# Norms, columns and gates of a hybrid attention and RWKV-7 layer moved beside other work

## The edit

- The norm of the first token block is done inside the modulation phase, on rows that come between the modulation pieces. x of that block is loaded behind the second modulation piece, and the first feed-forward weights are loaded at the end of that phase.
- The second norm of the last block and the scan columns of the last block move to the front of the window of the second scan. They were a window of their own, and the start of the next. The token shift of these columns is now a task of its own in the next window.
- The columns come in another order, values ahead of keys, and a task `Early` runs beside the shift: value transposes and the sums of squares of the keys, which `Inputs` did before.
- The gates of the own tokens are a task behind the attention, in front of the last scan. It ends with the loads of the first seven weight pieces of the own rows.
- The scan takes 0.75, 1.9 and 0.9 front steps for each of its own in the three groups, in place of 0.9 in all.

```diff
-            windows = [([first[0]], [FfnStart(k, weights, late)]),
-                       ([first[1]], [ffn[0]]),
-                       ([second[0], kept_own, project[0], shifts[0], inputs[0], scans[0], first[2]], [ffn[1]]),
-                       ([second[1], project[1], shifts[1], inputs[1], scans[1]], [ffn[2]]),
-                       ([second[2]], []),
-                       ([last_columns, inputs[2]], [last_keys]),
-                       ([scans[2], Finish(k, scans[2])], [attention])]
+            windows = [([], [FfnStart(k, weights, late)]),
+                       ([first[0]], [ffn[0]]),
+                       ([second[0], kept_own, project[0], shifts[0], inputs[0], scans[0], first[1]], [ffn[1]]),
+                       ([second[1], project[1], shifts[1], inputs[1], scans[1]], [ffn[2], second[2], last_columns]),
+                       ([shifts[2], inputs[2]], [last_keys]),
+                       ([scans[2], Finish(k, scans[2])], [attention, gates])]
...
-        return 3 if n < SETTLE else 0.9
+        return 3 if n < SETTLE else (0.75, 1.9, 0.9)[self.group.g]
...
 # modulation, SyncE
                 sp.dma_start(w[:, i % 2], k.d_w_ada[i]).then_inc(loaded[i % 2], 16)
-            load_x(sp, k, 0)
-            sp.wait_ge(k.x_loaded, XB[0])
+                if i == 1:
+                    load_x(sp, k, 0)
+            for n in range(FF_RAW):
+                weights.load(sp, n)
...
 # modulation, ScalarE
+            copy(0)
+            copy(1)
+            act.wait_ge(k.x_loaded, XB[0])
+            for kt in range(KT):
+                act.activation(squares[:, kt], x[:, kt], ACT.Square).then_inc(squared, 1)
+            copy(2)
+            act.wait_ge(inv_ready, 1)
+            act.activation(rstd[:], inv[:], ACT.Sqrt).then_inc(rstd_ready, 1)
+            copy(3)
+            act.wait_ge(gained, 2)
+            for i in range(SCALE_END, N):
+                n = KT // (N - SCALE_END)
+                for kt in range((i - SCALE_END) * n, (i - SCALE_END + 1) * n):
+                    scaled(kt)
+                copy(i)
...
+class Gates(Task):
+    LEAD, EACH = 2, KT // 2
...
+    def sp(self, sp):
...
+        sp.wait_ge(sem["na_hi"], 1)
+        for z in range(2):
+            load(z)
...
+            if t == self.length - 2:
+                sp.wait_ge(sem["proj_lo"], self.z0 + self.PIECES)
+                sp.wait_ge(sem["proj_ready"], self.o0 + self.PIECES)
+                self.prefetch(sp)
...
+    def pe(self, pe):
+        k, sem = self.k, self.k.sem
+        yield from idle(self.LEAD)
+        pe.wait_ge(sem["own_loaded"], 16 * 5)
+        pe.wait_ge(sem["na_scaled"], HEADS)
+        for z in range(self.PIECES):
+            n, part = divmod(z, 2)
+            pe.wait_ge(sem["proj_lo"], self.z0 + z + 1)
+            if n >= 2 and part == 0:
+                pe.wait_ge(sem["proj_evicted"], self.o0 + n - 1)
+            for kt in range(self.PK):
+                of = part * self.PK + kt
+                mm = three(pe, k.ps[:, 1 + n % 2], self.own_hi[:, of], self.own_lo[:, of], self.whi[:, z % 2, kt],
+                           self.wlo[:, z % 2, kt], of == 0, of == KT - 1)
+                if kt == self.PK - 1:
+                    mm.then_inc(sem["proj_ready"], 1)
+                yield
...
+class Early(Task):
+    length = 13
...
+    def pe(self, pe):
...
+        yield from idle(V_STREAMS + 1)
+        pe.wait_ge(sem["shifted"], of.s0 + V_STREAMS)
+        turned_values(0)
+        turned_values(1)
+        yield
```

More of the change, by code:

```diff
@@ L286, in _, with modulation @@
             dve.tensor_scalar(k.rest[:], k.rest[:], -1.0, 1.0, ALU.mult, ALU.add)
-def modulation(nc, k):
+def modulation(nc, k, weights):
     COLS = BANK
@@ L295, in modulation @@
     N = M_EARLY * D // COLS
+    SCALE_END = 2 * D // COLS
+    first = TOKENS[0]
+    x, hi, lo = k.x[0], k.h_hi[0], k.h_lo[0]
     with Phase(nc, "ada") as ph:
@@ L328, in _, with copy @@
                            k.par[:, c0:c0 + 2 * KT].rearrange("p (v t) -> p v t", v=2), ACT.Silu).then_inc(silu_ready, 1)
-            for i in range(N):
+            def copy(i):
                 act.wait_ge(rows_ready, i + 1)
@@ L333, in _, with scaled, piece @@
                 act.copy(rows[:, i % 2], ps[:, i % 2]).then_inc(rows_copied, 1)
+            def scaled(kt):
+                act.wait_ge(xn_ready, kt + 1)
+                if kt >= 2:
+                    act.wait_ge(lo_ready, kt - 1)
+                for to in (h[:, kt % 2], hi[:, kt]):
+                    for a, n, v in first.segs:
+                        mm = act.activation(to[:, a:a + n], xn[:, kt, a:a + n], ACT.Identity, bias=k.mod[:, kt, v:v + 1],
+                                            scale=k.gain[:, 0, v, kt:kt + 1])
+                mm.then_inc(hi_ready, 1)
+            copy(0)
[13 more added lines that the diff above has]
+                copy(i)
         @block.tensor
         def _(pe):
+            def piece(i):
+                if i >= 2:
+                    pe.wait_ge(rows_copied, i - 1)
+                pe.wait_ge(loaded[i % 2], 16 * (i // 2 + 1))
+                for kt in range(KT):
+                    mm = pe.matmul(ps[:, i % 2], sc[:, kt, :], w[:, i % 2, kt, :], start=kt == 0, stop=kt == KT - 1)
+                mm.then_inc(rows_ready, 1)
             def turn(i):
@@ L345, in _ @@
             pe.wait_ge(silu_ready, 1)
[L346 to L355, removed]
+            piece(0)
+            piece(1)
+            turn(0)
+            piece(2)
+            turn(1)
+            for kt in range(KT):
+                pe.wait_ge(squared, kt + 1)
+                mm = pe.matmul(ps[:, 4, 0:first.tn], k.ones[:], squares[:, kt], start=kt == 0, stop=kt == KT - 1)
+            mm.then_inc(summed, 1)
+            turn(2)
+            piece(3)
+            turn(3)
+            piece(4)
+            piece(5)
+            turn(4)
+            turn(5)
         @block.vector
@@ L400, with __init__ @@
 class Norm(Task):
-    def __init__(self, k, m, which, block, at, lead=0, end=SB_END):
-        self.k, self.m, self.which, self.block, self.lead = k, m, which, block, lead
+    def __init__(self, k, m, which, block, at, lead=0, end=SB_END, bank=3):
+        self.k, self.m, self.which, self.block, self.lead, self.bank = k, m, which, block, lead, bank
         tn = block.tn
@@ L1279, in dve, with __init__, act, token_values @@
         k.in_steps = c.n
+class Early(Task):
+    length = 13
+    def __init__(self, k, inputs):
+        self.k, self.of, self.group = k, inputs, inputs.group
+    def act(self, act):
+        k, sem, of, group, g, n = self.k, self.k.sem, self.of, self.group, self.group.g, self.group.n
+        def token_values(c):
+            act.wait_ge(sem["vt_ready"], of.i0 + c + 1)
+            act.copy(group.v_tok[:, c], k.ps[:, 3 + c % 2].rearrange("p (t f) -> p t f", f=P)).then_inc(sem["vt_done"], 1)
+        yield from idle(V_STREAMS + 2)
+        for i in range(HP):
+            act.wait_ge(sem["shifted"], of.s0 + V_STREAMS + i + 1)
+            act.activation(group.alpha[:, i], group.kappa[:, i], ACT.Square, scale=of.par("k_k", i)).then_inc(
+                sem["sq_ready"], 1)
+            token_values(i)
+            yield
+        for c in range(HP, n):
+            token_values(c)
+        yield
+        yield
+        act.wait_ge(sem["kk_inv"], g + 1)
+        act.activation(of.kk[:, 1], of.kk[:, 1], ACT.Sqrt).then_inc(sem["kk_root"], 1)
+        yield
+    def pe(self, pe):
+        k, sem, of, group, g, n = self.k, self.k.sem, self.of, self.group, self.group.g, self.group.n
+        def turned_values(c):
+            if c >= 2:
+                pe.wait_ge(sem["vt_done"], of.i0 + c - 1)
+            for hp in range(HP):
+                mm = pe.transpose(k.ps[:, 3 + c % 2, hp * P:(hp + 1) * P], group.beta[:, hp, c * CH:(c + 1) * CH], k.ident[:])
+            mm.then_inc(sem["vt_ready"], 1)
+        yield from idle(V_STREAMS + 1)
+        pe.wait_ge(sem["shifted"], of.s0 + V_STREAMS)
+        turned_values(0)
+        turned_values(1)
+        yield
+        for c in range(2, 5):
+            if c < n:
+                turned_values(c)
+            yield
+        yield
+        for hp in range(HP):
+            pe.wait_ge(sem["sq_ready"], HP * g + hp + 1)
+            for c in range(n):
+                at = 2 * (hp * n + c)
+                mm = pe.matmul(k.ps[:, 7, at:at + 2], group.alpha[:, hp, c * CH:(c + 1) * CH], k.same64[:, 0::HD],
+                               start=True, stop=True)
+        mm.then_inc(sem["kk_sum"], 1)
+        yield
+    def dve(self, dve):
+        k, sem, of, group, g, n = self.k, self.k.sem, self.of, self.group, self.group.g, self.group.n
+        ka0 = PAR["k_a"][0]
+        yield from idle(V_STREAMS + 2)
+        dve.tensor_scalar(of.ka_rest[:], k.par[:, ka0:ka0 + HP], -1.0, 1.0, ALU.mult, ALU.add).then_inc(sem["ka_rest_ready"], 1)
+        dve.wait_ge(sem["shifted"], of.s0 + V_STREAMS)
+        if of.own:
```

(121 more changed lines are left out.)

964 lines of the change are left out of this document (509 added, 455 removed).

## What the kernel has to compute

```python
mod_x = (silu(c) @ w_ada + b_ada)            # 9 rows: shift, scale and gate of three parts
x  = x  + 0.5 * mod_x[2] * swiglu(modulated_norm(x,  norm_ffn1, mod_x, 0), ffn1_wg, ffn1_wu, ffn1_wd)
xc = xc + 0.5 * mod_c[2] * swiglu(modulated_norm(xc, norm_ffn1, mod_c, 0), ffn1_wg, ffn1_wu, ffn1_wd)
px = modulated_norm(x,  norm_mix, mod_x, 3) @ w_in
pc = modulated_norm(xc, norm_mix, mod_c, 3) @ w_in
o_na = na_attention(qx, kx, vx, kc, vc, na_rpb)           # 8 heads, grid window and all context keys
feats = rwkv_prep(token_shift(px[..., OFF_RW:OFF_GATE], mu_prev, mu_next), ...)
# S_t = S_{t-1} diag(w_t) - (S_{t-1} kk_t)(kk_t*a_t)^T + v_t k_t^T ;  y_t = S_t r_t, both directions
o_rw = rwkv_out(y_x, feats, ...)
gates = sigmoid(px[..., OFF_GATE:] + b_gate)
x = x + mod_x[5] * (g_na * (o_na @ p_na) + g_rw * (o_rw @ p_rw)) @ w_out
x = x + 0.5 * mod_x[8] * swiglu(modulated_norm(x, norm_ffn2, mod_x, 6), ffn2_wg, ffn2_wu, ffn2_wd)
return rmsnorm(x, norm_final)
```

## Baseline

| | |
|---|---|
| median of 3 runs | 2360.35 us (2357.82 to 2410.72) |
| profiled execution | 2355.38 us, span of its slowest core 2353.6 us |
| TensorE matmul busy | 1948.0 us, 83% of the span |
| VectorE busy | 1274.0 us, 54% |
| ScalarE busy | 895.2 us, 38% |
| GpSimd busy | 252.7 us, 11% |
| mean granted TensorE clock of this core | 0.899 |

### Profiler output for the unedited kernel

How to read it: one execution, slowest core, us unless ns; L and a number is a source line. 1 busy time by engine, 2 the same in 40 slices (tenths; PEclk the granted TensorE clock), 3 DMA queues, 4 the chain that set the end, 5 groups by cost and what they waited for, 6 DMA issues and landing times. The chain is left out here.

```text
span 2353.6 us, 29164 instructions; the slowest of 8 cores (2326.0 to 2353.6 us)
## 1 busy us (share of the span) xinstructions
PE 1948.0 (83%) x11693; PEld 1688.0 (72%) x11693; DVE 1274.0 (54%) x1961; ACT 895.2 (38%) x1406; POOL 252.7 (11%) x243
## 2 busy tenths in 40 slices
PE   6399999998999888888997988896987488765787
PEld 3178888887898777788996877885885376653565
DVE  0277677754236954546337775554446544443675
ACT  1452222244325533336323643333344343223464
POOL 3220000001000211102004021101110110001000
PEclk9699999999999998999997989998988587677799
DMA  6446555624533211122534221121521010009783
GB/s 223 138 152 206 191 187 173 201 90 152 143 121 99 72 59 51 46 96 93 167 118 133 82 74 45 51 76 56 188 72 63 20 35 1 5 1 303 274 295 110
DMA packets 89174, 274.35 MB, mean 117 GB/s; under 512 B 7856, under 2 KB 36304, under 8 KB 81488
## 3 DMA queue, kind: packets, MB, share of 16 engines
q1 hardware_dynamic: 89040, 272.48, 35.7%
HBM read 262.07 MB, written 10.38 MB: 116 GB/s over the span
## 5 line engine op out<-in xcount | busy, mean ns | idle before, releaser
L221 PE MATMUL banks<-h_lo,ffn_w_hi 128*128 128x512 f32 (+2 forms) x1056 | 400.8, 380 | 29.7 <-DVE h_lo L474 29.7
L223 PE MATMUL banks<-h_hi,ffn_w_hi 128*128 128x512 f32 (+2 forms) x1056 | 385.6, 365 | 0.0
L222 PE MATMUL banks<-h_hi,ffn_w_lo 128*128 128x512 f32 (+2 forms) x1056 | 384.6, 364 | 0.0
L617 DVE TENSOR_TENSOR ffn_w_lo<-ffn_raw,ffn_w_hi 128x1024 fp32r<-128x1024 f32 x198 | 245.8, 1247 | 181.1 <-ACT ffn_w_hi L612 176.5
L612 ACT CAST ffn_w_hi<-ffn_raw 128x1024 fp32r<-128x1024 f32 x198 | 205.0, 1046 | 204.4 <-PE banks L223 193.8
L770 DVE SCALAR_TENSOR_TENSOR x_x<-banks,kept_gate,x_x 128x256 f32<-128x256 f32 (+2 forms) x352 | 181.5, 546 | 127.8 <-PE banks L223 127.7
L221 PEld LDWEIGHTS banks<-h_lo,ffn_w_hi 128*128 128x128 f32 x1056 | 205.2, 194 | 51.5 <-DVE h_lo L474 30.9
L221 PE MATMUL banks<-ffn_a_lo,ffn_w_hi 128*128 128x512 f32 (+2 forms) x528 | 204.9, 388 | 44.4 <-DVE x_x L770 16.0
L222 PEld LDWEIGHTS banks<-h_hi,ffn_w_lo 128*128 128x128 f32 x1056 | 204.9, 194 | 20.5 <-issue 2.4
L223 PEld LDWEIGHTS banks<-h_hi,ffn_w_hi 128*128 128x128 f32 x1056 | 204.1, 193 | 15.6
L2090 ACT CAST sc_guess<-banks 128x512 f16<-128x512 f32 x156 | 91.4, 588 | 293.6 <-PE banks L2264 239.8
(11 more groups left out here) (417 smaller groups left out, 3922.6 us busy)
## 6 DMA issues: line engine op xcount, KB each, us to landing
ffn_raw<-in_w_ffn_dram SPq DMA_DIRECT2D x198, 512.0 KB, 3.9
late_w<-in_w_ada_late_dram SPq DMA_DIRECT2D x64, 512.0 KB, 4.9
own_w_raw<-in_w_gu_dram SPq DMA_DIRECT2D x22, 1024.0 KB, 7.4
ada_ada_w<-in_w_ada_dram SPq DMA_DIRECT2D x6, 2048.0 KB, 8.9
own_w_raw<-in_w_down_dram SPq DMA_DIRECT2D x11, 1024.0 KB, 7.2
proj_raw<-in_w_rw_dram SPq DMA_DIRECT2D x20, 512.0 KB, 4.3
own_w_raw<-in_w_gate_dram SPq DMA_DIRECT2D x8, 1024.0 KB, 21.2
last_raw<-in_w_rw_dram SPq DMA_DIRECT2D x15, 512.0 KB, 4.2
```

The lines of the kernel that those rows point to most:

```text
L221: pe.matmul(out, whi, alo, start=start, stop=False)
L222: pe.matmul(out, wlo, ahi, start=False, stop=False)
L223: return pe.matmul(out, whi, ahi, start=False, stop=stop)
L617: dve.tensor_tensor(self.lo[:, n % FF_RING], self.raw[:, n % FF_RAW], self.hi[:, n % FF_RING].bitcast(F32), ALU.subtract).then_inc(self.k. ...
```

## Timing with the edit

Run time went down by 4.4%.

The changed kernel takes 2255.49 us (median of 4 runs, 2252.89 to 2387.71), beside 2359.09 us for the kernel before on the same chip. The ratio is 0.9563, with a 95% interval of 0.9538 to 0.9588: 103 us, or 4.4%, faster. The high end of the runs comes from a slower state of the chip that every kernel here falls into at times; the medians include such runs, and the ratios, here and in the experiments, leave them out.

The account below looks back on a forecast made before the run. It took TensorE to bound the kernel wherever a feed-forward block runs beside a scan. Savings of 25 + 20 + 5 + 15 + 50 = 115 us, less 15 held back, took 2360 to 2260 us, range 2222 to 2308.

Parts of the forecast that it names:

- the gates: End of the kernel: four gate chunks alone for 61.50 us move into the last scan's slots, charged 12 us, saving 50 us.
- the 15 us held back: Whole kernel: 15 us taken off the summed 115 us saving, for pacing that misses.
- The start: Ahead of the first feed-forward matmul: x load and first norm go between modulation pieces, credited 25 us, not 52.
- The middle: Last block: norm beside second scan about 20 us, columns there about 5, earlier shifts, values and key norms about 15.
- the terms of 20 + 5 and 15 us: Last block: norm beside second scan 20 us, columns filling waits 5; inputs of last scan shortened by 15.
- The 5 us of waits filled beside the columns: Second scan: the last block's columns move beside it; their work is conserved, so only about 5 us of filled waits.
- The path named for no gain: Inserted norm, column and gate steps stretch the scan's chain by about 100 us: 2355 us; chances 0.10 within 2%, 0.02 slower.

## Looking back

### Why the prediction was right, and which of its terms was not

The forecast was 2260 us, in a range of 2222 to 2308 us, and the kernel takes 2255.49 us. The main cause is the one that was argued: work that had a stretch of the span for itself now stands beside other work, so TensorE's idle time falls from 405.6 to 317.8 us at the same 11693 matmuls. The other 15 us are less busy time for the same matmuls, for which the forecast had no term. The total fits better than its terms do, and that is luck: the gates gave 30 us less than forecast, and 15 us that nobody forecast and the 15 us held back made up for it.

**The start, forecast 25 us: right in size, by two differences.** TensorE had been busy 10.25 of 52.30 us ahead of the first feed-forward matmul. 25 us were credited because the load of x would push the modulation pieces back. The last modulation matmul does start later, at 74.8 us instead of 63.4 (medians over the cores), but the norm between the pieces still brings the first feed-forward matmul 32.7 us forward. Only 25.5 us are left at the next window, for a reason that was not forecast: ScalarE waits 10.20 us for a row of c, and TensorE 7.43 us behind it. With the old start put back alone the kernel took 2276.18 us, 16 us more by the ratio, and the end of the last scan's inputs came 20.0 us later.

**The middle, forecast 20 + 5 + 15 = 40 us: right in the sum and in the two causes that were tested.** It was argued that the last block's norm and columns fill the second scan's waits, and that the shift and the inputs behind them get shorter. From the last projection split to the end of the inputs the lead grows from 40.6 to 82.8 us, which is 42.2. With the second scan finished ahead of norm and columns, the kernel was 22 us slower (ratio 0.9655 against 0.9563). With the value transposes and the sums of squares of the keys put behind the token shift, instead of beside it, it was 13 us slower (0.962). Both prices are near the terms of 20 + 5 and 15 us, within their uncertainty (15 and 8 us, estimated from the intervals of the ratios). The 5 us of waits filled beside the columns can't be seen by themselves: the idle time of the columns' own stretch went from 54.00 - 48.90 = 5.10 to 63.50 - 53.96 = 9.54 us. And not all of the 42.2 us is idle time. From the last projection split to the end of the inputs TensorE's idle time fell by 29.6 us (119.8 to 90.2) and its busy time by 13.4 us (512.4 to 499.0, all medians over the cores), with a granted clock of 0.86 to 0.88 before and 0.86 to 0.90 after.

**The gates, forecast 61.50 - 12 = 50 us: wrong, 20 us.** The failing step was that TensorE's idle time in the last scan's slots, about 32 us, is room for the gates, and that they cost that stretch 12 us. From the attention's last matmul to the first merge matmul the two traces give 204.3 us before and 184.4 after, so 19.9 us. Of that, the part up to the last write of `sc_u` grew by 30 us, from 119.3 to 149.6 us as a median over the cores (31.3 us in the differences of medians that give the 19.9). The part behind it shrank by 51.2 us (85.2 to 34.0) and not by the 61.50 that the gates had for themselves, since 11.10 us still pass between the scan's end and the first merge matmul. By the stretch rows, the stretch has no less idle time with the gates in it. Kernel before, slowest core:

```profile
1972.00:2091.00 119.00, 87.25 (x864) 78.29 (x863) 48.72 (x101) 35.80 (x84) 7.91 (x7) 0.69 0.01 3
```

The kernel with the gates moved to a window of their own, behind this stretch:

```profile
1890.00:2009.00 119.00, 87.24 (x864) 78.31 (x863) 48.54 (x101) 35.81 (x84) 7.92 (x7) 0.69 0.10 38
```

The changed kernel:

```profile
1892.00:2041.00 149.00, 110.86 (x958) 90.07 (x957) 68.12 (x113) 54.13 (x97) 8.01 (x7) 0.74 0.36 122
```

Idle time is 119.00 - 87.25 = 31.75 us before and 149.00 - 110.86 = 38.14 us after. It grew by 6 us, while 24 us of work were added. TensorE is idle there because it waits for the scan's own chain, which goes through VectorE and ScalarE. What it waited for in the stretch of the kernel before (engine, line and what ended the waits; us in total, times, longest):

```profile
PE banks L2263 <- DVE sc_joined L2138: 13.7, 8, 2.8
PE banks L2245 <- ACT sc_guess L2090: 8.1, 15, 0.8
PE banks L2254 <- DVE sc_guess L2142: 4.6, 4, 2.0
```

And in that of the changed kernel, where the longest single waits for VectorE have grown:

```profile
PE banks L1972 <- DVE sc_joined L1847: 16.2, 8, 5.8
PE banks L1963 <- DVE sc_guess L1851: 11.2, 4, 3.6
PE banks L1954 <- ACT sc_guess L1799: 3.5, 6, 0.8
```

The gates' splits stand in the queues of these two engines. With 88 of the 96 gate matmuls left out and the splits kept, the stretch was still 141.2 us long: of about 30 us, the matmuls cost 8.4 and the rest 22. So once the splits are there, the matmuls themselves do fit for the most part: the stretch with them has 110.86 - 89.28 = 21.58 us more TensorE work and is 8.4 us longer. What they would cost without the splits was not run.

One place in the trace of the changed kernel shows how. ScalarE in order of time:

```profile
1899.52 0.58 ACT L1799 CAST sc_guess<-banks 128x512 f16<-128x512 f32 x1 [0.30 <-PE banks L1973]
1904.40 1.90 ACT L2830 CAST gates_w_hi<-gates_raw 128x2048 fp32r<-128x2048 f32 x1 [4.30 <-DMA gates_raw<-in_w_gate_dram]
```

VectorE in order of time:

```profile
1900.49 0.69 DVE L1914 TENSOR_TENSOR sc_inverse<-kept_ident,banks 128x512 fp32r<-128x512 f32 x1 [1.48 <-PE banks L1987]
1906.33 2.29 DVE L2842 TENSOR_TENSOR gates_w_lo<-gates_raw,gates_w_hi 128x2048 fp32r<-128x2048 f32 x1 [5.15 <-ACT gates_w_hi L2830]
1908.54 0.42 DVE L1847 TENSOR_TENSOR sc_joined<-banks,kept_level 128x256 f16<-128x256 f32 x1
```

TensorE in order of time:

```profile
1902.90 0.28 PE L1996 MATMUL banks<-sc_inverse_t,sc_inverse 128*128 128x256 f32 x1
1909.02 0.23 PE L1972 MATMUL banks<-sc_joined,sc_guess 128*128 128x64 f16 x1 [5.84 <-DVE sc_joined L1847]
```

ScalarE waits 4.30 us for the first gate weights, which are asked for only when the attention is done. That late load is a small part of the price: on each core only the first of the eight splits waits for its load, for 3.2 to 5.0 us. VectorE's waits for ScalarE's half of a split are 11.3 to 12.6 us in total, in four of the eight. Here VectorE waits 5.15 us for ScalarE, then splits for 2.29 us. Only then comes `sc_joined`, 0.42 us long, for which TensorE has waited 5.84 us. The Trainium skill, page "Trainium Architecture — The Big Picture", section "Inside one NeuronCore", says that each engine has its own instruction stream and that the engines meet only through semaphores. By that, a step put into an engine's stream holds up what stands behind it, and these rows agree. The Trainium skill, page "VectorE: DVE Perf Modes", section "The TRN2 errata — SBUF-src ops pay a fixed extra latency per instruction", gives 2291 ns for an fp32 addition of two tensors with 2048 elements per partition. The trace agrees, with 2.29 us for a split, which is a subtraction of that size.

What the gates do give has two parts. With the gates in a window of their own, but their loads issued ahead, it takes 196.1 us from the attention's last matmul to the first merge matmul, 8.2 us less than before. Standing beside the scan gives 11.7 more. By the ratios, the gates alone cost 20 us more than beside the scan (0.9646 against 0.9563), with an estimated uncertainty of 11 us; in the trace 6 us of that lie in the own rows behind the gates, which take 181.9 us in place of 175.8.

**What was not forecast.** In the window of the first scan the lead grows by 15.1 us. By the rates in the source, the steps of the tasks behind ask for 275.8 front steps there before, and the feed-forward in front has 264, so the end of the third norm hangs over. The changed kernel asks for 258. That window takes 645.5 us before and 631.7 after, by the median of the cores' own differences. With the first scan's rate alone put back (271.8 asked) it takes 633.1 us, and with the value transposes and key sums alone put behind the shift (263 asked) 630.0. The kernel before with only the new rate (262 asked) takes 634.5 us for it. TensorE's idle time in that window is longer in the two that hang over: 66.0 us at 275.8, 59.8 at 271.8, and 56.2, 54.3 and 54.3 at 258, 263 and 262. Its length does so only in part, since 271.8 steps hang over too and cost 1.4 us, and the total of the kernel before did not get measurably shorter with the rate. So the cause of these 15 us is supported and not settled. From the end of the inputs to the end of the attention 6.7 us of lead are lost. There the length differs by core from 121.0 to 132.9 us in the kernel before and from 126.1 to 136.2 in the changed one, and the median over the cores lies between 124.2 and 134.1 us in the nine kernels that were traced, so these 6.7 us can't be told from the spread of cores and runs.

The sum is then 25.5 + 15.1 + 42.2 - 6.7 + 19.9 + 2.2 = 98.2 us for the median core, where the last 2.2 us fall in the own rows. The forecast had 25 + 40 + 50 less 15 held back for bad pacing, which is 100. The gates' term was 30 us too large. The 15 us held back and the 15 us found in the first scan's window made up for it. The path named for no gain, that the added steps stretch the scan's chain by 100 us, did act. It took 30 us, in the last scan's stretch, the only one where it was measured.

### What to carry to other kernels

Before counting idle time of the busiest engine as room for other work, look at what ends its waits. If that chain passes through the engines that prepare the added work, charge the preparation to it (here 2.3 us of VectorE and 1.9 us of ScalarE a piece, with eight pieces and the rest of the preparation costing 22 us of about 30). Work that had a stretch to itself gave about what was forecast for it here: 25.5 us of 25 for the first norm, and 42.2 of 40 for the last norm, the columns and the inputs. Where programs are interleaved by rates, add up the steps on both sides and look for a task that hangs over the end; in this case the price of an overhang was seen once (11 us) and once not (1.4 us).

### What the runs showed of the hardware that had not been expected

The stretch of the last scan without gates took 119.3 us in the kernel before, 118.9 us with the gates behind it, and 119.3 us in the run of the kernel before with the new rate (medians over the cores). The last of these was on a chip where the stretch from the first feed-forward matmul to the first projection split took 472.9 us against 445.4, and where TensorE's granted clock over the whole run was lower, as the view of the cores of that run shows. In the kernel before on the first chip the two dies had 0.902 and 0.900.

```profile
die 0 (median of its cores): 2369.3 us, clock 0.865
die 1 (median of its cores): 2361.9 us, clock 0.881
```

The lower clock was not granted evenly over the run. From the first feed-forward matmul to the first projection split, where TensorE is busy nearly all the time (436.6 of 445.4 us, and 465.4 of 472.9 on the second chip), it was 0.99 on every core of the first chip and 0.87 to 0.91 on the second, and the second was 6% slower. In the last scan's stretch it was 0.67 to 0.69 on the first chip and 0.67 to 0.72 on the second, TensorE was busy 87.5 us on both (medians over the cores), and the second was no slower. Whether that stretch would bear a lower clock without getting longer, because it waits for the other engines, these runs do not show.
